# Products by halves of the tokens before each norm, and a second home for the down weights

## The chip, the cores and the metric

The kernel runs on the 8 cores of one Trainium2 chip. Every core runs the same program on 1024 tokens: cores 0 and 1 hold one latent sample each, cores 2 to 5 four prompts of 256 tokens each, and cores 6 and 7 repeat two of these. The cores exchange nothing. The metric is the time of one execution in device microseconds (us) of the slowest core; lower is better. "Engines" below are PE (matrix products), ACT (activations), DVE (elementwise work), POOL (here it mostly issues weight loads) and SP (here it issues the other transfers).

## The reference

One layer with two feed-forward blocks around a mixer, and a norm ahead of each of the three and at the end:

```python
x = x + 0.5 * g1 * _swiglu(_modulate(_rmsnorm(x, p['norm_ffn1']), sh1, sc1),
                           p['ffn1_w_gate'], p['ffn1_w_up'], p['ffn1_w_down'])
mix, s_f, s_b = _mixer(_modulate(_rmsnorm(x, p['norm_mix']), sh2, sc2), s0_f, s0_b, n_rows, p)
x = x + g2 * mix
x = x + 0.5 * g3 * _swiglu(_modulate(_rmsnorm(x, p['norm_ffn2']), sh3, sc3),
                           p['ffn2_w_gate'], p['ffn2_w_up'], p['ffn2_w_down'])
# then a final _rmsnorm(x, norm_f)
def _rmsnorm(x, w): return x * rsqrt(mean(x * x, axis=-1) + EPS) * w
def _modulate(x, shift, scale): return x * (1 + scale) + shift
def _swiglu(x, wg, wu, wd): return (silu(x @ wg) * (x @ wu)) @ wd
```

The width of the model is 1024, that of the feed-forward blocks 2816. The vectors shift, scale and gate are products of the conditioning vector with `ada_w`. The last product of `_mixer` is with `w_o`; its first one, with `w_in`, gives q, k and v (here "qkv") and others, among them 32 columns of "rows" for the decays and betas. The mean of a norm runs over all 1024 channels of a token, so a token's norm needs all output channels of the product before it, but no other token.

## The kernel before, in words

Everything lies transposed: channels on the 128 partitions, tokens along the free dimension. `xT` is the residual, 8 tiles of 128 channels by 1024 tokens in f32; `uT` is the normed and modulated input of the next products, in bf16; `hT` is the hidden layer, 22 tiles of 128 by 1024, in the arena. PSUM has 8 banks of 128 by 512 f32. Banks 0 to 5 are used as three pairs `pst[0..2]`, a pair for one output tile of 1024 tokens; banks 6 and 7 take the norm's sums. A matmul takes a 128x128 weight tile and 512 tokens, a half. The first half is tokens 0 to 511.

The order on each engine is written out by hand; engines meet at counted semaphores (`Sig.up`, `Sig.at`), and each engine runs its list strictly in order. The stages are: norm and load of x; gate and up products of block 1 (`gate_up`, L386), with four pieces of `ada` products (L354) in it; its down products (`down`, L425); qkv with its convolutions on ACT and DVE (L454, L860 and on); the DeltaNet heads; a tail that ends in the products with `w_o` (L755); gate, up and down of block 2; the final norm and the output.

A down or `w_o` stage goes over the 8 output tiles j. For each j, PE does the first half's products and then the second half's (22 matmuls a half in `down`, 8 in `w_o`), DVE adds each half onto `xT` (`x_update`, L1086), ACT squares it (`square`, L795), and PE sums the squares over channels with a matrix of ones (`norm_sum` two tiles late, L361, `norm_last`, L367). After the last tile comes the norm's chain: ACT takes Ln and Exp of each half's sums (`rstd_of`, L802 and L804), DVE multiplies each `xT` tile half by it (`apply`, L1076, two buffers `scr`), ACT adds the shift and writes `uT` (L812). All eight tiles of the first half come before those of the second. PE starts the next stage on the first half of three output tiles, then does their second half. At the end of the kernel DVE writes the normed tiles to `yT` in the arena (L1422), and SP stores each (L1501).

Weights come through a ring of four slots (`RING = 4`), in the fixed order of `chunks`. A chunk is issued by POOL as eight DMAs (L1439) which turn f32 in memory into bf16 on chip; POOL first waits until the chunk four places before it has been used. Gate and up weights of block l are 11 chunks ("gu", each for 4 output tiles of the 44), `ada` 18, down 8 a block. In the first block the order is ada 0 to 3, gu 0 to 3, ada 4 and 5, gu 4 to 6, ada 6 to 9, gu 7 to 10, down 0 to 7, then qkv and rows.

## Time and profile before

| what | us |
|---|---|
| median of 3 runs | 1296.91 |
| lowest, highest | 1294.41, 1350.66 |
| the profiled execution's own time | 1294.12 |
| its span, slowest core (core 1) | 1292.6 |
| PE busy, share of the span | 1087.3, 84% |
| DVE busy | 630.4, 49% |
| ACT busy | 502.5, 39% |
| POOL busy | 422.8, 33% |

The spans of the eight cores lie between 1287.5 and 1292.6 us. The trace was taken of one execution; its times are counted from the first instruction of the core. Where a group of instructions waited, the view names the line that released it. A busy PE is one with matmuls in flight; the granted clock (PEclk, 1.00 is 2.4 GHz, 0.50 is 1.2 GHz) says at what speed. The DMA share is that of the core's 16 DMA engines; in saturated stretches it reads slightly over 1. GB/s counts bytes as they are written on chip.

### The profile page before, as it was taken

The page shows a single profiled execution, that of the slowest core. Times are in us where ns is not written, and L with a number is a line of the kernel's source. Part 1 is how long each engine was busy: PE and PEld are TensorE (multiplying, and loading weights), DVE is VectorE, ACT ScalarE, POOL GpSimd, SP SyncE. Part 2 cuts the span into 40 slices and gives each one's busy share as a digit, 9 for nine tenths or more (in the row PEclk, how much of TensorE's full clock was granted, in tenths as well). Part 3 has the DMA queues.
Part 4 walks back from the last instruction along what each step waited for, and adds up shares of the span by engine and source line. Part 5 has one row for each costly group of instructions (what it writes and reads, how often), then busy time and mean ns, then how long its engine had stood idle before and what let it go on. Part 6 is the DMA issues. An engine that isn't in the chain of part 4 may idle for free.

```text
span 1292.6 us, 22746 instructions; the slowest of 8 cores (1287.5 to 1292.6 us)
## 1 busy us (share of the span) xinstructions
PE 1087.3 (84%) x8198; PEld 553.8 (43%) x8198; DVE 630.4 (49%) x1191; ACT 502.5 (39%) x721; POOL 422.8 (33%) x797
## 2 busy tenths in 40 slices
PE   1299949999889678888888878787889989999994
PEld 0144424444344344545353535454544434444441
DVE  4511101111778574869696877777557341111114
ACT  3311101101898745556465656465511341111111
POOL 5524362334230314141424334241513212322410
PEclk9999969999899779999999999999999989999997
DMA  9986996587472235170707163433589545664733
GB/s 199 161 109 81 135 134 75 68 131 115 67 91 26 23 48 64 33 89 14 90 16 89 21 82 37 65 47 44 74 115 197 69 60 67 79 75 45 78 35 131
DMA packets 116030, 102.77 MB, mean 80 GB/s; under 512 B 16208, under 2 KB 110672, under 8 KB 115920
## 3 DMA queue, kind: packets, MB, share of 16 engines
q0 software_dynamic: 100368, 79.94, 51.1%
q1 hardware_dynamic: 15552, 21.36, 5.1%
q8 instruction: 69, 1.13, 0.4%
q14 instruction: 41, 0.34, 0.1%
HBM read 168.57 MB, written 12.58 MB: 140 GB/s over the span
## 4 chain that ended last, share of the span: by engine, by line
PE 65%; DVE 11%; ACT 9%; issue 9%; DMA 4%; POOL 2%; DVEq 0%; ACTq 0%; POOLq 0%
PE ps L386 24%; PE ps L425 12%; PE ps L554 9%; DMA t_ring<-w_ada 3%; PE ps L372 2%; PE ps L723 2%; PE ps L755 2%; POOL t_ring L1439 2%; PE ps L454 2%; PE ps L620 2%; PE ps L612 1%; PE ps L583 1%; PE ps L580 1%; DVE t_scr L1178 1%; DVE t_arena L1260 1%
## 5 line engine op out<-in xcount | busy, mean ns | idle before, releaser
L386 PE MATMUL ps<-t_uT,t_ring 128*128 128x512 bf16 x1408 | 315.3, 387 | 16.6 <-DMA t_ring<-w_gu 6.2
L386 PEld LDWEIGHTS ps<-t_uT,t_ring 128*128 128x128 bf16 x1408 | 139.5, 99 | 191.0 <-issue 36.5
L554 PE MATMUL ps<-t_uT,t_ring 128*128 128x512 bf16 x736 | 184.6, 396 | 21.7 <-ACT t_xT L937 10.3
L1093 DVE TENSOR_TENSOR t_arena<-t_scrb,ps 128x1024 bf16<-128x1024 bf16 x44 | 53.7, 1221 | 262.9 <-PE ps L386 245.9
L425 PE MATMUL ps<-t_arena,t_ring 128*128 128x512 bf16 x704 | 153.9, 379 | 0.0
L1439 POOL DMA_DIRECT2D t_ring<-w_gu x176 | 93.1, 612 | 166.6 <-PE ps L386 95.9
L827 ACT ACTIVATE t_scrb<-ps 128x1024 bf16<-128x1024 f32 x44 | 45.1, 1024 | 263.9 <-PE ps L386 263.8
L1463 POOL COPY t_arena<-t_cb 128x256 bf16<-128x256 bf16 x80 | 44.0, 577 | 274.2 <-PE ps L620 274.2
L795 ACT ACTIVATE t_scrb<-t_xT 128x512 bf16<-128x512 f32 x64 | 37.4, 623 | 209.4 <-PE ps L361 121.0
L554 PEld LDWEIGHTS ps<-t_uT,t_ring 128*128 128x128 bf16 x736 | 68.4, 100 | 100.0 <-issue 39.0
L1439 POOL DMA_DIRECT2D t_ring<-w_down x128 | 67.7, 569 | 127.3 <-PE ps L386 84.3
L1086 DVE SCALAR_TENSOR_TENSOR t_xT<-ps,t_modx,t_xT 128x512 f32<-128x512 f32 x48 | 36.1, 751 | 148.7 <-PE ps L425 131.3
L425 PEld LDWEIGHTS ps<-t_arena,t_ring 128*128 128x128 bf16 x704 | 68.9, 98 | 83.1
L454 PE MATMUL ps<-t_uT,t_ring 128*128 128x512 bf16 x384 | 92.2, 392 | 5.9 <-ACT t_uT L812 5.6
L1439 POOL DMA_DIRECT2D t_ring<-w_ada x144 | 76.8, 623 | 49.8 <-PE ps L386 46.5
L974 ACT ACTIVATE t_arena<-ps 128x512 bf16<-128x512 f32 x80 | 44.5, 595 | 67.8 <-PE ps L612 67.4
L967 ACT ACTIVATE t_arena<-ps 128x512 f32<-128x512 f32 x64 | 37.4, 600 | 81.5 <-PE ps L584 81.4
L1260 DVE TENSOR_TENSOR t_arena<-ps,t_cb 128x512 bf16<-128x512 f32 x96 | 61.4, 681 | 8.9 <-PE ps L601 8.9
L454 PEld LDWEIGHTS ps<-t_uT,t_ring 128*128 128x128 bf16 x384 | 36.7, 99 | 51.5 <-issue 13.9
L977 ACT ACTIVATE t_arena<-ps 128x512 bf16<-128x512 f32 x96 | 52.4, 607 | 10.6 <-PE ps L620 10.6
L361 PE MATMUL ps<-t_scrb,t_cb 128*128 128x512 bf16 x56 | 19.1, 436 | 30.6 <-ACT t_scrb L795 30.4
L655 PE MATMUL ps<-t_arena,t_xT 128*128 128x128 bf16 x128 | 17.4, 217 | 31.1 <-DVE t_arena L1284 13.8
(213 smaller groups left out, 1658.7 us busy)
## 6 DMA issues: line engine op xcount, KB each, us to landing
t_ring<-w_gu POOLq DMA_DIRECT2D x176, 128.0 KB, 7.1
t_ring<-w_ada POOLq DMA_DIRECT2D x144, 128.0 KB, 7.7
t_ring<-w_down POOLq DMA_DIRECT2D x128, 88.0 KB, 4.3
t_ring<-w_cxab POOLq DMA_DIRECT2D x64, 128.0 KB, 9.7
t_ring<-w_qkv POOLq DMA_DIRECT2D x48, 128.0 KB, 8.2
t_xT<-xT SPq DMA_DIRECT2D x8, 512.0 KB, 19.3
x_s<-t_xT SPq DMA_DIRECT2D x8, 512.0 KB, 4.7
t_ring<-w_zg POOLq DMA_DIRECT2D x64, 64.0 KB, 4.3
```

What stands on the lines that cost most here:

```text
L386: i = e.matmul(ps[:, half * 512:(half + 1) * 512], lhsT=r[:, o:o + 128], rhs=uT[:, c, half * 512:(half + 1) * 512], start=(c == 0), stop=( ...
L425: i = e.matmul(pst[(44 + j) % 3][:, half * 512:(half + 1) * 512], lhsT=r[:, ft * 128:(ft + 1) * 128], rhs=hT[:, ft, half * 512:(half + 1) ...
L454: m_ = e.matmul(pst[i % 3][:, half * 512:(half + 1) * 512], lhsT=r[:, o + c * 128:o + (c + 1) * 128], rhs=uT[:, c, half * 512:(half + 1) * ...
L554: m_ = e.matmul(b, lhsT=r[:, part * 1024 + c * 128:part * 1024 + (c + 1) * 128], rhs=uT[:, c, cols], start=(c == 0), stop=(c == 7))
L795: e.activation(out=scrb[j % 2][:, c], in_=xT[:, j, c], func=AF.Square).then_inc(*nsq.up((k, j, half)))
L827: e.activation(out=scrb[ft % 2][:], in_=pst[(2 * ft) % 3][:], func=AF.Silu).then_inc(*sg.up((l, ft)))
L974: e.activation(out=blocks(Rm[d], b, d), in_=bank(2 * d + 1 - lv % 2).rearrange("p (t n b) -> p t n b", t=8, b=b), func=AF.Identity).then_i ...
L977: e.activation(out=blocks(RT[d], b, 1 - d), in_=bank(2 * d + lv % 2).rearrange("p (t n b) -> p t n b", t=8, b=b), func=AF.Identity).then_i ...
L1093: e.tensor_tensor(out=hT[:, ft, :], in0=scrb[ft % 2][:], in1=pst[(2 * ft + 1) % 3][:], op=ALU.mult).then_inc(*hm.up((l, ft)))
L1260: e.tensor_tensor(out=blocks(Mh[d], b, d), in0=bank(2 * d + lv % 2).rearrange("p (t n b) -> p t n b", t=8, b=b), in1=blocks(over(merge[d][ ...
L1439: e.dma_start(out=ring[s][:, c * width // 8:(c + 1) * width // 8], in_=src[:, c * width // 8:(c + 1) * width // 8]).then_inc(*w_in_slot[s] ...
L1463: e.tensor_copy(out=stale(Mh[d], MERGE[lv], d), in_=stale(over(identb, 8), MERGE[lv], d)).then_inc(*aside.up((h, d, lv + 1)))
```

## The change

Three things change.

First, `down` and the `w_o` stage go through all eight tiles of the first half and then all eight of the second, product m = 0 to 15 with half = m // 8, in single banks that rotate over six. The norm's sums are made per half (`half_sum`), one matmul each. ACT's and DVE's lists (`norm`, `update_and_norm`) put the first half's Ln, Exp, scaling and shift in between the second half's updates and squares. The next stage begins with the first half of six gate or up products (before: three), and in qkv with the first half of three tiles and of the row columns; then come the second halves. The final norm works in place in `xT`, which is what SP stores.

Second, since a down weight chunk is now used in both halves, all eight of a block stay on chip: `wdn`, 22528 elements a partition in the arena behind `hT`. They leave the ring and its order. POOL issues down chunk j right behind gu chunk 3 + j, with no wait of its own but that the arena is free (in block 1: the first norm's last reads; in block 2: the last `w_o` product).

Third, `w_o`'s two chunks stay in their ring slots until their second half's use, and qkv's banks are turned by one pair so that they follow the order in which the down banks come free; the row columns move from bank 7 to bank 6.

The diff, cut to its core:

```diff
+        wdn = arena[:, 22528:45056].rearrange("p (j n) -> p j n", j=8)
-        add_down(0, 0, 8)
...
-            add_chunk(("w_o", g), w_o[g], 4096, (wo_mm, g * 4 + 3))
+            add_chunk(("w_o", g), w_o[g], 4096, (wo_mm, (g * 4 + 3, 1)))
...
+        def down_bank(l, m):
+            return bank(m % 6)
+        def wo_bank(m):
+            return bank((4 + m) % 6)
+        def first_bank(n):
+            return bank((2 + n) % 6)
+        def gu_pair(n):
+            return pst[(n - 5) % 3]
...
             def gate_up(l, f0, f1):
+                if f0 == 0:
+                    for half in range(2):
+                        for n in range(6):
+                            if half:
+                                q.wait_ge(*(hm if n % 2 else sg).at((l, n // 2, 0)))
+                            elif l:
+                                q.wait_ge(*xup.at((1, 2 + n, 1)))
+                            s_ = u_mm if n % 2 else g_mm
+                            gu_half(l, n, half, first_bank(n)).then_inc(*s_.up((l, n // 2) if half else (l, n // 2, 0)))
...
+            def half_sums(k, m):
+                for n in ([6, 7] if m == 8 else [] if m in (0, 1, 9) else [m - 2]):
+                    half_sum(k, n)
             def down(l, k):
+                for m in range(16):
+                    half, j = m // 8, m % 8
+                    q.wait_ge(*ld_dn[j].at(l))
+                    if m < 6:
+                        q.wait_ge(*(hm.at((l, 20)), sg.at((l, 21)), hm.at((l, 21)))[m // 2])
+                    else:
+                        q.wait_ge(*xup.at((k, (m - 6) % 8, (m - 6) // 8)))
+                    for ft in range(NFT):
+                        q.wait_ge(*hm.at((l, ft)))
+                        i = e.matmul(down_bank(l, m), lhsT=wdn[:, j, ft * 128:(ft + 1) * 128], rhs=hT[:, ft, half * 512:(half + 1) * 512],
+                                     start=(ft == 0), stop=(ft == NFT - 1))
+                    i.then_inc(*dn_mm.up((l, j, half)))
+                    half_sums(k + 1, m)
+                half_sum(k + 1, 14)
+                half_sum(k + 1, 15)
...
             for half in range(2):
                 for i in range(3):
+                    q.wait_ge(*xup.at((0, 2 + 2 * i + half, 1)))
                     m_ = qkv_half(i, half)
...
-            row_columns()
+                row_columns(half)
...
+            def norm(k):
+                for j in range(NT):
+                    square(k, j, 0)
+                rstd_of(k, 0)
+                square(k, 0, 1)
+                square(k, 1, 1)
+                for j in range(NT):
+                    if k < 3:
+                        apply(k, j, 0)
+                    if j % 2:
+                        square(k, 2 + j // 2, 1)
+                square(k, 6, 1)
+                square(k, 7, 1)
+                rstd_of(k, 1)
+                if k < 3:
                     for j in range(NT):
+                        apply(k, j, 1)
...
+            def update_and_norm(k):
+                for j in range(NT):
+                    x_update(k, j, 0)
+                x_update(k, 0, 1)
+                x_update(k, 1, 1)
+                for j in range(NT):
+                    normed(k + 1, j, 0)
+                    if j % 2:
+                        x_update(k, 2 + j // 2, 1)
+                x_update(k, 6, 1)
+                x_update(k, 7, 1)
+                for j in range(NT):
+                    normed(k + 1, j, 1)
...
+            def load_down(l, j):
+                if l == 0:
+                    q.wait_ge(*u_done.at((0, 6, 1)))
+                    q.wait_ge(*u_odd.at((0, 7, 1)))
+                else:
+                    q.wait_ge(*wo_mm.at((7, 1)))
+                for c in range(8):
+                    e.dma_start(out=wdn[:, j, c * 352:(c + 1) * 352], in_=w_down[l][j][:, c * 352:(c + 1) * 352]).then_inc(*ld_dn[j].up(l, 16))
+
+            for j in range(NT):
+                load_to(chunk_of[("gu", 0, 3 + j)] + 1)
+                load_down(0, j)
             load_to(chunk_of[("cxab", 0)] + 1)
...
-                if i == 3:
+                if i == 1:
                     q.wait_ge(*row_mm.at("rp"))
```

`norm` is ACT's list, `update_and_norm` DVE's, `load_down` POOL's. ACT's `gate` and DVE's `up` follow: the first three pairs of tiles by halves, the others as before. `gu_half` now also waits for its chunk at each product.

## Rows read from the trace of the kernel before

**Rows 1.** The page, chain that ended last: shares by engine.
```profile
PE 65%; DVE 11%; ACT 9%; issue 9%; DMA 4%; POOL 2%; DVEq 0%; ACTq 0%; POOLq 0%
```

**Rows 2.** Waits of PE, whole span: line, releaser, us, times, longest.
```profile
PE ps L354 <- DMA t_ring<-w_ada: 21.0, 3, 10.7
```

**Rows 3.** Timeline, PE around 320: start, us, engine, line, operation, count, [idle before].
```profile
310.78 9.66 PE L425 MATMUL ps<-t_arena,t_ring 128*128 128x512 bf16 x44
320.28 1.03 PE L361 MATMUL ps<-t_scrb,t_cb 128*128 128x512 bf16 x4
...
326.96 1.20 PE L454 MATMUL ps<-t_uT,t_ring 128*128 128x512 bf16 x2 [4.32 <-ACT t_uT L812]
...
343.06 1.75 PE L482 MATMUL ps<-t_ring,t_uT 128*128 128x32 bf16 x64
```

**Rows 4.** Timeline, ACT and DVE around 320.
```profile
320.55 0.75 DVE L1086 SCALAR_TENSOR_TENSOR t_xT<-ps,t_modx,t_xT 128x512 f32<-128x512 f32 x1 [4.00 <-PE ps L425]
320.97 1.15 ACT L795 ACTIVATE t_scrb<-t_xT 128x512 bf16<-128x512 f32 x2 [8.78 <-PE ps L361]
...
322.20 1.28 ACT L802 ACT_TABLE_LOAD   x1
...
324.28 0.63 ACT L804 ACTIVATE t_rstd<-t_rstd 128x512 f32<-128x512 f32 x1
...
326.11 1.32 ACT L812 ACTIVATE t_uT<-t_scr,t_mod 128x512 bf16<-128x512 f32 x2
...
337.44 1.39 ACT L812 ACTIVATE t_uT<-t_scr,t_mod 128x512 bf16<-128x512 f32 x2 [0.29 <-DVE t_scr L1076]
...
339.86 1.11 ACT L860 ACTIVATE t_scr<-ps,t_PT 128x1024 f32<-128x1024 f32 x1 [1.03 <-PE ps L454]
```

**Rows 5.** Timeline of PE around 1030, after w_o.
```profile
1030.22 1.03 PE L361 MATMUL ps<-t_scrb,t_cb 128*128 128x512 bf16 x4
...
1035.62 1.20 PE L386 MATMUL ps<-t_uT,t_ring 128*128 128x512 bf16 x2 [3.04 <-ACT t_uT L812]
...
1040.91 23.41 PE L386 MATMUL ps<-t_uT,t_ring 128*128 128x512 bf16 x96 [0.42 <-ACT t_uT L812]
```

**Rows 6.** Timeline around 1272, the end.
```profile
1272.23 1.03 PE L361 MATMUL ps<-t_scrb,t_cb 128*128 128x512 bf16 x4
...
1277.23 10.69 DVE L1422 SCALAR_TENSOR_TENSOR t_arena<-t_xT,t_PT,t_rstd 128x512 f32<-128x512 f32 x16 [3.98 <-ACT t_rstd L804]
```

**Rows 7.** Windows: us, busy PE, PEld, DVE, ACT, POOL, granted clock, DMA, GB/s.
```profile
125.00:160.00 35.00, 35.00 (x164) 15.84 (x163) 6.11 (x5) 5.59 (x6) 16.18 (x31) 1.00 1.05 138
165.00:200.00 35.00, 18.18 (x101) 8.25 (x102) 2.53 (x4) 2.05 (x2) 19.71 (x39) 0.68 1.09 146
...
345.00:425.00 80.00, 74.23 (x470) 35.74 (x468) 64.28 (x134) 73.27 (x78) 16.91 (x32) 0.98 0.43 54
1031.00:1046.00 15.00, 9.53 (x22) 2.54 (x21) 10.52 (x16) 12.91 (x20) 4.16 (x8) 0.66 0.59 70
1046.00:1190.00 144.00, 144.00 (x669) 65.29 (x668) 26.59 (x23) 24.27 (x25) 42.33 (x80) 1.00 0.57 67
```

**Rows 8.** Windows of 5 us, the same columns.
```profile
160.00:165.00 5.00, 4.91 (x108) 3.52 (x106) 1.22 (x1) 0.26 (x1) 1.92 (x4) 1.00 0.13 13
```

**Rows 9.** Timeline of POOL: DMA issues of weights.
```profile
120.04 8.45 POOL L1439 DMA_DIRECT2D t_ring<-w_gu  x16 [9.58 <-PE ps L386]
...
163.08 4.24 POOL L1439 DMA_DIRECT2D t_ring<-w_ada  x8 [9.58 <-PE ps L386]
```

**Rows 10.** Timeline of PE at 175 to 242.
```profile
175.63 0.99 PE L354 MATMUL ps<-t_scb,t_ring 128*128 128x1 bf16 x32 [10.72 <-DMA t_ring<-w_ada]
182.81 59.50 PE L386 MATMUL ps<-t_uT,t_ring 128*128 128x512 bf16 x256 [6.18 <-DMA t_ring<-w_gu]
```

**Rows 11.** The page, DMA issues: count, KB each, us to landing.
```profile
t_ring<-w_gu POOLq DMA_DIRECT2D x176, 128.0 KB, 7.1
...
t_ring<-w_down POOLq DMA_DIRECT2D x128, 88.0 KB, 4.3
```

More of the change, by code:

```diff
@@ L250, in build_nc @@
         ld_c = [sig(f"const_in{i}") for i in range(5)]
+        ld_dn = [sig(f"down_in{i}") for i in range(8)]
         ld_x = [sig(f"x_in{i}") for i in range(8)]
@@ L297, in add_gu @@
                 add_chunk(("gu", l, f2), w_gu[l][f2], 4096, (u_mm, (l, f2 * 2 + 1)))
-        def add_down(l, j0, j1):
-            for j in range(j0, j1):
-                add_chunk(("down", l, j), w_down[l][j], 2816, (dn_mm, (l, j)))
         def add_ada(g0, g1):
@@ new lines, in gate_up, with half_sum @@
+                for n in range(max(6, 2 * f0), 2 * f1):
+                    if n < 9:
+                        q.wait_ge(*hm.at((l, n - 6)))
+                    else:
+                        q.wait_ge(*(hm if (n - 3) % 2 else sg).at((l, (n - 3) // 2)))
+                    for half in range(2):
+                        i = gu_half(l, n, half, gu_pair(n)[:, half * 512:(half + 1) * 512])
+                    i.then_inc(*(u_mm if n % 2 else g_mm).up((l, n // 2)))
+            def half_sum(k, m):
+                half, j = m // 8, m % 8
+                q.wait_ge(*nsq.at((k, j, half)))
+                e.matmul(bank(6 + half), lhsT=onesb, rhs=scrb[j % 2][:, half * 512:(half + 1) * 512], start=(j == 0), stop=(j == 7)).then_inc(*nmm.up((k, j, half)))
@@ L771, in _ @@
                 dn_out(n, range(8))
-            for j in range(NT):
-                tail(18 + j)
-                if j >= 2:
-                    norm_sum(2, j - 2)
-            norm_sum(2, 6)
-            norm_last(2)
+            for m in range(16):
+                half, j = m // 8, m % 8
+                c0 = (j % 4) * 128
+                q.wait_ge(*loaded(("w_o", j // 4)))
+                r = slot(("w_o", j // 4))
+                q.wait_ge(*(mi_b.at(5 + m // 2) if m < 6 else xup.at((1, (m - 6) % 8, (m - 6) // 8))))
+                for c in range(8):
+                    q.wait_ge(*mi_a.at(c))
+                    i = e.matmul(wo_bank(m), lhsT=r[:, c * 512 + c0:c * 512 + c0 + 128], rhs=mi[:, c, half * 512:(half + 1) * 512], start=(c == 0), stop=(c == 7))
+                i.then_inc(*wo_mm.up((j, half)))
+                half_sums(2, m)
+            half_sum(2, 14)
+            half_sum(2, 15)
             gate_up(1, 0, NFT)
@@ L784, in _ @@
             q = Lane(e)
-            def square(k, j):
-                for half in range(2):
-                    c = slice(half * 512, half * 512 + 512)
-                    if k == 0:
-                        q.wait_ge(*x_pos.at(j))
-                    else:
-                        q.wait_ge(*xup.at((k - 1, j, half)))
-                    if j >= 2:
-                        q.wait_ge(*nmm.at((k, j - 2)))
-                    e.activation(out=scrb[j % 2][:, c], in_=xT[:, j, c], func=AF.Square).then_inc(*nsq.up((k, j, half)))
@@ L806, in apply, with square @@
-            def apply(k):
-                for half in range(2):
-                    c = slice(half * 512, half * 512 + 512)
+            def square(k, j, half):
+                c = slice(half * 512, half * 512 + 512)
+                q.wait_ge(*(x_pos.at(j) if k == 0 else xup.at((k - 1, j, half))))
+                if j >= 2:
+                    q.wait_ge(*nmm.at((k, j - 2) if k == 0 else (k, j - 2, half)))
+                e.activation(out=scrb[j % 2][:, c], in_=xT[:, j, c], func=AF.Square).then_inc(*nsq.up((k, j, half)))
@@ L849, in _ @@
             for j in range(NT):
-                square(0, j)
-            rstd_of(0)
-            ffn(0, 0)
-            apply(1)
+                square(0, j, 0)
+                square(0, j, 1)
+            rstd_of(0, 0)
+            rstd_of(0, 1)
+            apply_first()
+            gate(0)
+            q.wait_ge(*hm.at((0, NFT - 1)))
+            norm(1)
             def qkv_mid(i):
@@ L1043, in _ @@
             out_rs(7)
-            for j in range(NT):
-                square(2, j)
-            rstd_of(2)
-            ffn(1, 2)
+            norm(2)
+            gate(1)
+            q.wait_ge(*hm.at((1, NFT - 1)))
+            norm(3)
         @block.vector
@@ L1467, in _ @@
                         e.tensor_copy(out=blocks(Mh[d], 64, d), in_=blocks(over(identb, 8), 64, d)).then_inc(*aside.up((h + 1, d, 1)))
-            load_to(len(chunks))
+            for j in range(NT):
+                load_to(chunk_of[("gu", 1, 3 + j)] + 1)
+                load_down(1, j)
+            for j in range(NT):
+                q.wait_ge(*ld_dn[j].at(1))
             for s in range(RING):
```

211 lines of the change are left out of this document (79 added, 132 removed).

## The prediction

> **What bounds the kernel now.** I read the chain that ended last first: PE holds 65% of it, and the 9% "issue" is mostly PE's own sequencing [rows 1]. So time is won where PE stands still or creeps, and lost where it is made to wait anew. The timeline then shows three places where it does, all at a norm. After the first down stage the last product ends at 320.28, the first qkv matmul starts at 326.96, and matmuls then come in pairs at the pace of `uT` [rows 3]. The same follows the `w_o` stage, from 1030.22 on [rows 5], and after 1272.23 PE is done and the final norm runs alone to the end [rows 6]. The windows show the price in clock as well: mean 0.66 over 1031 to 1046, against 1.00 in 1046 to 1190 [rows 7]. The waits of PE name the fourth place, loads: 21.0 us on `ada` chunks, the longest 10.7 [rows 2], followed by 6.18 on gu 7 [rows 10].
>
> Let E be the start of the norm's sums right behind the last product: 320.28, 1030.22 and 1272.23. A matmul of 512 tokens costs 0.216 us, 44 of them lie between 310.78 and 320.28 [rows 3]. The change leaves the number of matmuls as it is, one of each pair of sums included.
>
> **The chain behind the last product, as the change leaves it.** The last update runs from E + 0.27 to 1.02, the last square ends at E + 1.84 [rows 4]. Its sum and the way to ACT take some 0.45 (a matmul lasts 0.4, estimated from 9.66 us for 44 that start within 9.50), so Ln starts at E + 2.3. Exp started 0.80 behind the load's end, which is Ln and the step to it, and took 0.63 [rows 4], so Exp ends at E + 3.7. The table load of 1.28 that stood before Ln [rows 4] moves to the first half's Ln, far ahead of E: ACT does only Square, Ln, Exp and Identity from there, and at 326.11 Identity followed Exp with no load. DVE scales the first tile until E + 4.6. `uT` tiles come at 0.8 us each: 16 of them fill 326.11 to 338.83 [rows 4]. The second half's eight end at E + 4.6 + 6.4 = E + 11.0. The first half's tiles were done beside the products.
>
> **Down to qkv.** Before, ACT's first qkv work starts at 339.86, E + 19.6 [rows 4]. After, PE waits for the last square until E + 2.1, runs 24 matmuls of first halves (5.2) and half of the row columns (0.9, half of 1.75 [rows 3]) to E + 8.2, then creeps with `uT` until E + 11.0. The first tile is whole at E + 11.4. The stage behind is ACT's (73.27 busy of 80.00) more than PE's [rows 7], so what counts is ACT's start: **8.2 us** gained, and the 1 to 3 us that PE still lacks cost nothing.
>
> **w_o to gate and up.** Before, 102 matmuls (three pairs and 96) end at 1064.32 [rows 5]; the first six products are 96 of them, so they end at 1063.0, E + 32.8. After: 48 matmuls from E + 2.1 to 12.5. The second halves reuse the banks, so the first waits for the first gate's Silu. ACT is free at 11.0, loads Silu's table (1.28, by the load in rows 4) and needs some 0.6: PE restarts at 13.0 and ends at 13.0 + 10.4 = E + 23.4. **9.4 us** gained. Beside the second half's products DVE has 2 scalings and 1 update for every 2 tiles, about 2.5 us (0.8 each), 10 in all, where PE has four products and sums of 1.95 (9 x 0.216), 7.8. The 2.2 between them has the last three products as cover; if that is gone, the last update is late by up to 2.2. I take nothing, and keep 0 to 2.2.
>
> A table load costs what its row shows, 1.28: the square before it ended at 322.12, it started at 322.20, and only Ln's 0.80 lies between its end and Exp [rows 4]. The Trainium skill, page "ScalarE: Activation LUTs", section "What ACT_TABLE_LOAD costs", adds a drain of about 1.38 to each switch, 2.66 together; by that the six products would end 1.4 later and the gain here be 8.0. The trace does not show such a drain on either side of the load.
>
> **The end.** Before, 16 scalings take 10.69 from 1277.23 (0.668 each), end at 1287.92, and the span ends at 1292.6, 4.7 later and 20.4 behind E [rows 6]. After, eight remain: E + 3.8 + 5.3 + 4.7 = E + 13.8. **6.6 us** gained. In place or not makes no difference to DVE.
>
> Together 24.2.
>
> **What the loads cost.** A gu or `ada` chunk is 8 x 128 KB = 1.05 MB, a down chunk 8 x 88 KB = 0.72 MB [rows 11]. In the first block down 0 goes in behind gu 3, and down 1, 2 and 3 behind gu 4, 5 and 6, ahead of `ada` 6 to 9. That is the stretch in which the DMA engines are full: share 1.05 at 138 GB/s from 125 to 160, 1.09 at 146 from 165 to 200 [rows 7]. POOL's issue itself (4.2 us for eight, rows 9) is no bound; each down chunk adds that much, with POOL idle 9.58 before 120.04. Downs 0 and 1 fall where the engines had gaps. From 121.5 on, the queue holds gu 5 and 6, `ada` 6 to 9 and gu 7, 7.34 MB, and now down 2 and 3, 1.44 MB: 8.78 MB. At 138 GB/s that is 63.6 us, gu 7 lands at 185.1; before, PE got it at 182.81 [rows 10]. That is 2.3 later; only part of 10.4 us for two down chunks, since the engines stood at 0.13 from 160 to 165 [rows 8], where the ring let nothing go. At 146 GB/s gu 7 could land by 181.6 and nothing is lost; below nothing is excluded, as `ada` 9 still leaves at 163.08 [rows 9] with gu 7 behind it. Later, gu 10 is needed twelve products (41.4 us) after gu 7; with down 4 to 6 between there are 14.1 MB from 121.5, at 138 GB/s until 223.6, less 41.4 is 182.2: no further wait. I take 138, since that row is the same mixture of chunks: 2.3. The clock was low while PE starved (0.68 over 165 to 200) and rose a little after 182.8; the stretch at 1.2 GHz after a restart may now be anything from nothing to the 10.2 us that (1 - 0.66) x 2 x 15 gives for rows 7, so 0 to 5.1 us; I take 1, as the restart shifts by only 2.3. Cost **3.3 us**.
>
> The Trainium skill, page "HBM Reference", section "Specifications (TRN2)", gives a core about 358 GB/s with its neighbour busy; weights are read in f32, so 179 GB/s as they land. By that page gu 7 would be on time (8.78 MB take 49 us) and the loads cost nothing. The rows reach 146 with full engines, so I go by them.
>
> In the second block nothing is late. Its DMA share was 0.57 [rows 7], PE has three chunks (41 us) in the ring at E, and gu 3 and down 0 are issued at once after `w_o`. A gu and a down chunk take 12.8 us at 138 GB/s, against 13.8 for a chunk's four products. `w_o`'s slots come free later, gu 2 by some 7 us, gu 3 hardly, with over 20 us in hand. The down stage loses its ring: nothing waited there, nothing is won. SP's spills of `xT` bunch in the second half, 4.7 us apart, beside idle DMA engines. The `hm` waits, the turned banks and the row columns' early read cost nothing: the banks' earlier users are done at least one product before.
>
> **The sum.** 1294.1 (the profiled execution's own time; span 1292.6) - 24.2 + 3.3 = 1273.2. The median of the runs shown is 2.8 above that execution, the lowest 0.3; I put **1274**. About 2% is what a measurement of this kernel tells from no change, here 26 us, so the likeliest case is a gain that just misses it.
>
> **Rivals.** (1) As above, 1274, its own range 1268 to 1280: chance 0.55. (2) The loads hide wholly and the clock does not fall again beside the norms, where I counted ACT's pace alone; PE restarts are then full speed at 182.8: 1294.1 - 24.2 - 2 = 1268; chance 0.15. For it: 146 GB/s in the second row; against it: the extra 1.44 MB in a full stretch. (3) The full stretch runs at 125 GB/s, as eight cores read more at once: gu 10's 14.1 MB end at 234.3, less 41.4 is 192.9, 10.1 late, and 3 of clock: 1283; chance 0.15. (4) The qkv stage does not pass its early start on, since DVE (64.28 of 80) and ACT alternate there on loops with waits of their own: 8.2 back, 1282; chance 0.08. Against it: both are busy from their first tile on, and the stage is a chain of 24 tiles. (5) Slower. The mechanism is the same queue, gu 7 to 10 behind the downs from 121 to 230. The loss equals the gain when gu 10 lands 24.2 late: 14.1 MB in 127 us, below 111 GB/s. At 100 GB/s the loss is 38 and the time 1308. No saturated row is under 138; chance 0.05. (6) The first half's norm is not done beside the products: some wait in ACT's or DVE's list holds it until E, the 24.2 are gone and the loads stay, 1297 to 1298. Against it: it needs under 15 us in a list that has the second half's products beside it, 15.6 us in `w_o` and 39 in `down`; chance 0.02.
>
> The range 1266 to 1289 takes in 1 to 4 and leaves out 5 and 6 and the tails. Faster by over 2% means under 1271: case 2 and a fringe of 1, 0.20; slower by over 2%, above 1322.8, is the far end of 5, 0.02; within, 0.78.
>
> **What would show it.** At each of the three E's: no table load before the second half's Ln; PE's first matmul of the next stage about 2 us behind E and the six gate and up products done by E + 23; ACT's first qkv work at E + 11; the span's end at E + 14. At `ada` 8 PE waits where before it was `ada` 9, and gu 7 comes 2 to 3 us later. The prediction is wrong if gates after 185 wait for gu 8 to 10, if the last update in `w_o` is late, or if the qkv stage ends no earlier than before by what it starts.

## The result, and the profile after

The changed kernel takes 1281.6 us, median of 6 runs (1280.19 to 1282.58); the kernel before took 1297.08 in 6 runs, two of which, 1350.66 and 1352.51, fell in a slower state that one die of the chip enters now and then and are left out of the ratio. The ratio is 0.9887, 95% interval 0.9873 to 0.9902: 14.7 us less, a gain of 1.1%. The forecast was 1274 and a range of 1266 to 1289. The sign, the place and most of the gain came as worked out. The time is 7.6 longer than forecast: the interval allows a gain of at most 0.0127 of 1297, 16.5 us, where 20.9 was forecast against the profiled execution.

The chain that ended last in the kernel after, shares of the span by engine; PE's share is that of [rows 1], issue has gone from 9% to 8% and DMA from 4% to 5%:

```profile
PE 65%; DVE 10%; ACT 9%; issue 8%; DMA 5%; POOL 1%; SPq 1%; DVEq 0%; ACTq 0%; POOLq 0%
```

Now the three boundaries, in the views of [rows 3 to 6]: start in us, duration, engine, line, operation, count and, in brackets, idle time before it and what ended it. First PE and ACT of after behind the first down stage, where E, the start of the sums behind the last product, is 326.87:

```profile
326.87 0.59 PE L421 MATMUL ps<-t_scrb,t_cb 128*128 128x512 bf16 x2
328.81 0.38 PE L421 MATMUL ps<-t_scrb,t_cb 128*128 128x512 bf16 x1 [1.35 <-ACT t_scrb L802]
329.19 5.34 PE L466 MATMUL ps<-t_uT,t_ring 128*128 128x512 bf16 x24
334.36 0.96 PE L495 MATMUL ps<-t_ring,t_uT 128*128 128x32 bf16 x32
...
328.04 0.63 ACT L802 ACTIVATE t_scrb<-t_xT 128x512 bf16<-128x512 f32 x1 [4.34 <-DVE t_xT L1097]
329.29 0.69 ACT L808 ACTIVATE t_rstd<-ps,t_epsc 128x512 f32<-128x512 f32 x1 [0.62 <-PE ps L421]
330.07 0.63 ACT L810 ACTIVATE t_rstd<-t_rstd 128x512 f32<-128x512 f32 x1
...
336.66 1.39 ACT L815 ACTIVATE t_uT<-t_scr,t_mod 128x512 bf16<-128x512 f32 x2 [0.29 <-DVE t_scr L1106]
338.66 1.12 ACT L880 ACTIVATE t_scr<-ps,t_PT 128x1024 f32<-128x1024 f32 x1 [0.62 <-PE ps L466]
```

PE starts qkv 2.3 behind E, where it stood until E + 6.7 before, and has 24 matmuls in a row, the first halves. Ln stands behind the square with no table load between. The last of the second half's eight `uT` tiles is done at 338.05, E + 11.2, and ACT's first qkv work starts at E + 11.8 where it was E + 19.6 [rows 4].

The same for `w_o`, E = 1031.97 (before [rows 5]):

```profile
1031.97 0.59 PE L421 MATMUL ps<-t_scrb,t_cb 128*128 128x512 bf16 x2
...
1034.29 10.52 PE L396 MATMUL ps<-t_uT,t_ring 128*128 128x512 bf16 x48
1045.30 12.89 PE L396 MATMUL ps<-t_uT,t_ring 128*128 128x512 bf16 x59 [0.49 <-ACT t_scrb L851]
...
1041.76 1.39 ACT L815 ACTIVATE t_uT<-t_scr,t_mod 128x512 bf16<-128x512 f32 x2 [0.29 <-DVE t_scr L1106]
1043.16 1.28 ACT L851 ACT_TABLE_LOAD   x1
1044.46 1.09 ACT L851 ACTIVATE t_scrb<-ps 128x512 bf16<-128x512 f32 x2
...
1032.24 0.75 DVE L1097 SCALAR_TENSOR_TENSOR t_xT<-ps,t_modx,t_xT 128x512 f32<-128x512 f32 x1 [1.19 <-PE ps L784]
```

The x48 is the first halves' share of the first six products. PE then waits 0.49 for the first gate's Silu, at E + 13.3, and the other 48 end at 1055.8 (1045.30 + 10.5), E + 23.9, where all were done at E + 32.8. The last update, at E + 0.27, waits for PE, so DVE is not late.

The end, E = 1265.67, and the table load of this norm, which stands 34 us ahead of it beside the products (before [rows 6]):

```profile
1231.59 1.28 ACT L808 ACT_TABLE_LOAD   x1 [3.84 <-PE ps L421]
...
1265.67 0.59 PE L421 MATMUL ps<-t_scrb,t_cb 128*128 128x512 bf16 x2
...
1269.60 5.39 DVE L1109 SCALAR_TENSOR_TENSOR t_xT<-t_xT,t_PT,t_rstd 128x512 f32<-128x512 f32 x8 [2.91 <-ACT t_rstd L810]
```

Eight scalings instead of sixteen, and the span ends at 1278.7, E + 13.0, against E + 20.4.

Then the loads, which gave part of it back. PE of after in the stretch of [rows 10]:

```profile
167.54 0.99 PE L363 MATMUL ps<-t_scb,t_ring 128*128 128x1 bf16 x32 [2.09 <-DMA t_ring<-w_ada]
174.99 0.99 PE L363 MATMUL ps<-t_scb,t_ring 128*128 128x1 bf16 x32 [6.46 <-DMA t_ring<-w_ada]
182.24 0.99 PE L363 MATMUL ps<-t_scb,t_ring 128*128 128x1 bf16 x32 [6.26 <-DMA t_ring<-w_ada]
191.13 9.20 PE L396 MATMUL ps<-t_uT,t_ring 128*128 128x512 bf16 x34 [7.90 <-DMA t_ring<-w_gu]
```

Where one `ada` chunk was waited for 10.72 us, now three are, 14.8 together, and gu 7 comes at 191.13 instead of 182.81. The windows of after, in the columns of [rows 7] (us, busy PE, PEld, DVE, ACT, POOL, granted clock, DMA share, GB/s):

```profile
125.00:160.00 35.00, 35.00 (x164) 15.87 (x163) 6.11 (x5) 5.12 (x5) 26.74 (x51) 1.00 1.13 143
165.00:200.00 35.00, 12.29 (x148) 6.88 (x146) 1.34 (x3) 1.02 (x1) 34.79 (x68) 0.61 1.16 154
121.50:191.00 69.50, 46.93 (x385) 24.01 (x383) 9.23 (x11) 6.15 (x6) 55.36 (x106) 0.83 1.13 147
1031.00:1046.00 15.00, 13.15 (x61) 5.71 (x59) 7.24 (x12) 10.48 (x15) 8.45 (x16) 1.00 1.15 155
```

The DMA engines moved more than I had assumed (147 GB/s instead of 138), and still gu 7 was later. In the last row PE is busy 13.15 of 15 us at the full 2.4 GHz, where it was 9.53 at 0.66 [rows 7].

**The stretches.** Each is the median over the eight cores of the profiled execution, from start times read in the timelines. E1, E2, E3 are the three E's, and the DeltaNet stage runs from qkv's end to the first product behind it. The 28.4 us from there to `w_o` are the same in both and are left out.

| stretch, us | before | after | difference |
|---|---|---|---|
| start to first gate/up product | 62.1 | 63.6 | +1.5 |
| to the first down product | 178.6 | 183.7 | +5.1 |
| down stage to E1 | 78.13 | 78.78 | +0.65 |
| E1 to ACT's first qkv work | 19.56 | 11.79 | -7.77 |
| to qkv's end | 91.98 | 91.78 | -0.2 |
| DeltaNet stage | 538.4 | 540.1 | +1.7 |
| `w_o` to E2 | 31.31 | 31.95 | +0.64 |
| E2 to the second down stage | 163.83 | 154.91 | -8.92 |
| down stage to E3 | 78.13 | 78.78 | +0.65 |
| E3 to the end | 20.45 | 13.04 | -7.41 |

They add to -14.1; the profiled executions differ by 13.9 (1294.1 and 1280.19).

Two of the smaller differences say less than they seem to, since they compare one execution with one. In the profiled execution of before, cores 0 to 3 had a granted clock of 0.81 to 0.82 for 15 us behind gu 7, cores 4 to 7 had 1.00. Core 0, then core 4:

```profile
195.00:210.00 15.00, 15.00 (x59) 6.21 (x58) 2.44 (x2) 1.02 (x1) 4.23 (x8) 0.81 0.68 88
```

```profile
195.00:210.00 15.00, 14.89 (x69) 6.76 (x70) 2.44 (x2) 3.00 (x3) 4.23 (x8) 1.00 0.78 98
```

The stretch to the first down product was 179.1 to 180.1 on the first four cores and 176.3 to 178.2 on the others, whose median is 177.3. And four other runs below have the loads of after up to that point (e2, e3, e8, e9): there the same stretch took 182.0, 181.7, 181.3 and 179.5, so 183.7 is the longest of five. Against 177.3 the five are 4.3 longer in the mean, 2.2 to 6.4 over the runs.

### The profile page after: what moved, and what is told of

The parts are those of the page before. It is cut to its first block, busy times and chain, and to the rows that moved or that the text cites. A ratio compares the mean times of both kernels' runs of the same rounds, so it can differ in the third digit from the quotient of the medians.

```text
span 1278.7 us, 22846 instructions; the slowest of 8 cores (1274.2 to 1278.7 us)
## 1 busy us (share of the span) xinstructions
PE 1078.8 (84%) x8198; PEld 553.1 (43%) x8198; DVE 631.0 (49%) x1197; ACT 505.4 (40%) x727; POOL 422.5 (33%) x797
## 4 chain that ended last, share of the span: by engine, by line
PE 65%; DVE 10%; ACT 9%; issue 8%; DMA 5%; POOL 1%; SPq 1%; DVEq 0%; ACTq 0%; POOLq 0%
PE ps L396 24%; PE ps L438 12%; PE ps L569 10%; DMA t_ring<-w_gu 3%; PE ps L381 3%; PE ps L738 2%; PE ps L784 2%; DMA t_xT<-xT 2%; PE ps L635 2%; PE ps L627 1%; PE ps L598 1%; PE ps L595 1%; PE ps L466 1%; DVE t_scr L1218 1%; PE ps L616 1%
## 5 line engine op out<-in xcount | busy, mean ns | idle before, releaser
L396 PE MATMUL ps<-t_uT,t_ring 128*128 128x512 bf16 x1408 | 308.4, 382 | 13.7 <-DMA t_ring<-w_gu 13.2
L396 PEld LDWEIGHTS ps<-t_uT,t_ring 128*128 128x128 bf16 x1408 | 138.4, 98 | 182.2 <-issue 19.6
L569 PE MATMUL ps<-t_uT,t_ring 128*128 128x512 bf16 x736 | 184.3, 396 | 22.1 <-ACT t_xT L957 10.3
L1138 DVE TENSOR_TENSOR t_arena<-t_scrb,ps 128x1024 bf16<-128x1024 bf16 x38 | 46.4, 1221 | 228.4 <-PE ps L396 228.4
L438 PE MATMUL ps<-t_arena 128*128 128x512 bf16 x704 | 156.2, 379 | 0.0
L855 ACT ACTIVATE t_scrb<-ps 128x1024 bf16<-128x1024 f32 x38 | 38.9, 1024 | 250.9 <-PE ps L396 250.9
L1471 POOL DMA_DIRECT2D t_ring<-w_gu x176 | 94.3, 622 | 126.4 <-PE ps L396 54.6
L802 ACT ACTIVATE t_scrb<-t_xT 128x512 bf16<-128x512 f32 x64 | 39.3, 627 | 182.0 <-DVE t_xT L1097 167.6
L438 PEld LDWEIGHTS ps<-t_arena 128*128 128x128 bf16 x704 | 68.9, 98 | 83.1
L466 PE MATMUL ps<-t_uT,t_ring 128*128 128x512 bf16 x384 | 88.6, 383 | 1.2 <-ACT t_uT L815 0.9
L1489 POOL DMA_DIRECT2D t_arena<-w_down x128 | 69.9, 695 | 4.4 <-ACT t_uT L842 2.6
L1471 POOL DMA_DIRECT2D t_ring<-w_qkv x48 | 25.4, 571 | 124.9 <-PE ps L466 101.0
## 6 DMA issues: line engine op xcount, KB each, us to landing
t_xT<-xT SPq DMA_DIRECT2D x8, 512.0 KB, 19.6
```

What stands on the lines that cost most here:

```text
L396: i = e.matmul(ps, lhsT=r[:, o:o + 128], rhs=uT[:, c, half * 512:(half + 1) * 512], start=(c == 0), stop=(c == 7))
L438: i = e.matmul(down_bank(l, m), lhsT=wdn[:, j, ft * 128:(ft + 1) * 128], rhs=hT[:, ft, half * 512:(half + 1) * 512], start=(ft == 0), stop ...
L466: m_ = e.matmul(pst[(i + 2) % 3][:, half * 512:(half + 1) * 512], lhsT=r[:, o + c * 128:o + (c + 1) * 128], rhs=uT[:, c, half * 512:(half ...
L569: m_ = e.matmul(b, lhsT=r[:, part * 1024 + c * 128:part * 1024 + (c + 1) * 128], rhs=uT[:, c, cols], start=(c == 0), stop=(c == 7))
L802: e.activation(out=scrb[j % 2][:, c], in_=xT[:, j, c], func=AF.Square).then_inc(*nsq.up((k, j, half)))
L1138: e.tensor_tensor(out=hT[:, ft, :], in0=scrb[ft % 2][:], in1=gu_pair(2 * ft + 1)[:], op=ALU.mult).then_inc(*hm.up((l, ft)))
```

## The experiments

Ratios are against the kernel before, measured beside each run (its medians there were 1296.1, 1294.5 and 1293.1, so that times of different experiments compare by their ratios). A difference from the changed kernel is the difference of the two ratios times 1296, and carries both intervals, some 2.5 us each way, for e6 3.2.

**Is the gain the overlap?** `e3_no_overlap` keeps the change but does both halves' norm behind the last product, at all three boundaries. ACT's list is shown; DVE's is changed in the same way.

```diff
-                for j in range(NT):
-                    square(k, j, 0)
-                rstd_of(k, 0)
...
+                for half in range(2):
+                    for j in range(NT):
+                        square(k, j, half)
+                rstd_of(k, 0)
+                rstd_of(k, 1)
+                if k < 3:
+                    for half in range(2):
+                        for j in range(NT):
+                            apply(k, j, half)
```

> The changed kernel with its products by halves, but ACT's and DVE's lists put every update and square ahead of both halves' Ln, Exp, scaling and shift, so no norm work lies beside the second half's products. Theory (the gain is the overlap): each of the three boundaries goes back to what it was, 7.8 + 8.9 + 7.3 = 24 longer less what six first halves still save at the gate products (1 to 2), so 1281.6 + 22 = 1304. Rival (the gain comes from the order by halves itself, fewer table loads and denser PE work): less than half of that comes back, under 1293.

Measured: 1305.15, ratio 1.0066 (1.0052 to 1.008), 23.2 more than the changed kernel. The stretches behind the three E's are 20.06, 163.76 and 19.85, those of before within 0.6. ACT and PE of this run, in the timeline behind the first down stage:

```profile
327.39 1.28 ACT L808 ACT_TABLE_LOAD   x1
328.69 0.69 ACT L808 ACTIVATE t_rstd<-ps,t_epsc 128x512 f32<-128x512 f32 x1
...
332.15 1.20 PE L466 MATMUL ps<-t_uT,t_ring 128*128 128x512 bf16 x2 [4.25 <-ACT t_uT L815]
333.82 1.25 PE L466 MATMUL ps<-t_uT,t_ring 128*128 128x512 bf16 x2 [0.47 <-ACT t_uT L815]
```

The table load, PE's wait for the first `uT` and the pairs are back. Halves without the overlap gain nothing: the gain comes with the norm work beside the products, and the table load that leaves the chain with it is part of that.

**Each boundary alone.** `e8_no_overlap_w_o` and `e9_no_overlap_first` do this at one boundary only (in ACT's list `k == 2` in e8 and `k == 1` in e9, in DVE's `k == 1` and `k == 0`); e8's edit in ACT's list:

```diff
             def norm(k):
+                if k == 2:
+                    for half in range(2):
+                        for j in range(NT):
+                            square(k, j, half)
+                    rstd_of(k, 0)
+                    rstd_of(k, 1)
...
+                    return
```

> The changed kernel with the overlap taken away at one place, the norm behind w_o: there all updates and squares come ahead of both halves' Ln, Exp, scaling and shift; the other two boundaries keep it. Theory (each boundary's gain is its own): the stretch from the last w_o product to the down products of block 2 goes from 154.9 back to about 163.8, everything else stays: 1281.6 + 8.9 = 1290.5. Rival (the boundaries share it, by clock or by loads that then come earlier): the time moves by less than 6 or more than 12.

> The changed kernel with the overlap taken away at the first norm only, the one ahead of qkv. Theory (each boundary's gain is its own, and the DeltaNet stage of the changed kernel is 1.7 longer than before only by how its pauses fall against the clock): from the last down product to ACT's first qkv work 20.0 again instead of 11.8, that is +8.2; the stretch from the last qkv product to the first dn_out product either stays at 540 to 542 (time 1290) or goes back to the 538.4 of the kernel before if the long pause is what sets the clock's phase (time 1287 to 1288). Rival (PE bounds qkv, not ACT, so the early start is not passed on): the loss is under 4.

Measured at `w_o`: 1286.38, ratio 0.9935 (0.9918 to 0.9951), 6.2 more than the changed kernel. The stretch from E2 to the down stage is 163.67, 8.76 longer, as expected; the kernel's time rose by 2.5 less than that, and less than the 8.9 expected. In the profiled execution the start and the gates of the first block, which the edit doesn't touch, were 1.3 and 2.5 shorter than in after and the DeltaNet stage 1.6 longer, so this is the scatter of these stretches. PE of this run, E = 1028.63:

```profile
1033.79 0.38 PE L396 MATMUL ps<-t_uT,t_ring 128*128 128x512 bf16 x1 [2.83 <-ACT t_uT L815]
...
1038.80 31.53 PE L396 MATMUL ps<-t_uT,t_ring 128*128 128x512 bf16 x132 [0.42 <-ACT t_uT L815]
```

At the first norm: 1286.01, ratio 0.9944 (0.993 to 0.9958), 7.4 more. E1 to ACT's first qkv work is 20.11, 8.3 longer, and the stretch to qkv's end 1.2 longer. So the qkv stage passes on ACT's early start, all of it within the interval: had it not (rival 4), this run would have cost nothing.

**What do the loads cost, and why?** `e2_loads_only` is the kernel before with the eight down weights on chip and the change's order of loads; halves and norms stay as before.

```diff
-        add_down(0, 0, 8)
...
-                    q.wait_ge(*loaded(("down", l, j)))
+                    q.wait_ge(*ld_dn[j].at(l))
...
-                    r = slot(("down", l, j))
+                    r = wdn[:, j, :]
...
+            for j in range(NT):
+                load_to(chunk_of[("gu", 0, 3 + j)] + 1)
+                load_down(0, j)
```

> The kernel before, with only the down weights on chip and their loads where the change put them; products, norms and their order are those of before. It measures the loads' cost by itself. Theory: gu 7 comes 6 to 8 us late and the time is 1297 + 6 = 1303. The prediction's own figure for the same term gives 3.3, so 1300. Rival (the loads cost nothing, the gain is short because the halves give less than 24): 1297.

Measured: 1299.46, ratio 1.003 (1.0019 to 1.0042): 3.9 us, 2.5 to 5.4. The prediction's 3.3 lies in that; the theory I held after reading the two traces, 6 to 8, was too big. Its gates (from the first product to the first down product) are 182.0, 3.4 longer than before and 4.7 longer than on cores 4 to 7 of before, so the loads cost about this without the halves too.

`e1_downs_late` is the changed kernel with all eight down loads of the first block behind gu 10, so that none is in the full stretch:

```diff
+            load_to(chunk_of[("gu", 0, 10)] + 1)
             for j in range(NT):
-                load_to(chunk_of[("gu", 0, 3 + j)] + 1)
                 load_down(0, j)
```

> The changed kernel with one thing moved: all eight down chunks of block 1 are issued behind gu 10, not each behind gu 3 + j. Theory (the down chunks ahead of ada 6 to 9 and gu 7 are what made gu 7 late): gu 7's first product starts at about 183 us, as in the kernel before, not at 190; down 0 still lands before the down stage. Time 1281.6 - 6 = 1275 to 1276. Rival (gu 7 was late because the first gate product itself started 1 to 3 us later in every core and the rest is the chip's read rate of that run): gu 7 stays at 188 or later and the time within 1.5 of 1281.6. A second rival (late downs land after PE needs them): gu 7 is early, but PE waits on down chunks in the down stage and the time is 1280 or more.

Measured: 1276.86, ratio 0.9853 (0.9839 to 0.9866), 4.4 less than the changed kernel. PE of this run:

```profile
179.61 0.99 PE L363 MATMUL ps<-t_scb,t_ring 128*128 128x1 bf16 x32 [11.06 <-DMA t_ring<-w_ada]
187.18 3.14 PE L396 MATMUL ps<-t_uT,t_ring 128*128 128x512 bf16 x7 [6.57 <-DMA t_ring<-w_gu]
```

One `ada` wait of 11 and one of 6.6 for gu 7, as before the change. This run's first product stands at 65.27 against 62.04 in the kernel before, so gu 7 comes 121.9 behind it, before 120.8, after 126.9 (medians over the cores 120.6, 119.95 and 126.35).

`e6_downs_early` keeps the chunks' order and moves downs 0 to 3 into the gaps before 125: still ahead of `ada`, but no longer in the full stretch.

```diff
-            for j in range(NT):
-                load_to(chunk_of[("gu", 0, 3 + j)] + 1)
-                load_down(0, j)
+            for name, j0, j1 in ((("gu", 0, 3), 0, 2), (("ada", 5), 2, 3), (("gu", 0, 4), 3, 4),
+                                 (("gu", 0, 7), 4, 5), (("gu", 0, 8), 5, 6), (("gu", 0, 9), 6, 7), (("gu", 0, 10), 7, 8)):
+                load_to(chunk_of[name] + 1)
+                for j in range(j0, j1):
+                    load_down(0, j)
```

> The changed kernel's chunk order, with downs 0 and 1 behind gu 3, 2 behind ada 5 and 3 behind gu 4 (before ada 6 to 9 all the same, but in the stretch where the DMA engines had gaps), 4 to 7 behind gu 7 to 10 as in the change. Theory (the cost is that downs 2 and 3 stand in the full stretch from 121 us on, not that they come before the ada chunks): gu 7 back to 183 to 185, time as e1_downs_late, 1277. Rival (any 2.9 MB ahead of gu 7 makes it late, or downs 4 to 6 between gu 8 to 10 cost too): 1280 to 1282.

Measured: 1276.45, ratio 0.9862 (0.9842 to 0.9882), 3.2 less than the changed kernel. PE of this run:

```profile
175.28 0.99 PE L363 MATMUL ps<-t_scb,t_ring 128*128 128x1 bf16 x32 [10.28 <-DMA t_ring<-w_ada]
183.22 7.00 PE L396 MATMUL ps<-t_uT,t_ring 128*128 128x512 bf16 x19 [6.94 <-DMA t_ring<-w_gu]
```

gu 7 is 120.7 behind the first product (median over the cores 120.1), that of the kernel before. The difference in time is just as large as its interval; the place of gu 7 is clear. So what costs is bytes in the full stretch, not a down load ahead of `ada` as such.

**Can the stall itself be taken away?** The kernels before and after wait some 17 and 23 us for `ada` 6 to 9 and gu 7: four chunks in a row on which PE spends 0.9 us each. `e4_spread` puts them between gu 7 to 10 and the downs behind gu 8, 9 and 10.

```diff
-        add_ada(6, 10)
-        add_gu(0, 7, 11)
+        add_gu(0, 7, 8)
+        add_ada(6, 7)
+        add_gu(0, 8, 9)
+        add_ada(7, 8)
+        add_gu(0, 9, 10)
+        add_ada(8, 10)
+        add_gu(0, 10, 11)
...
-                load_to(chunk_of[("gu", 0, 3 + j)] + 1)
+                load_to(chunk_of[("gu", 0, 8 + min(j // 2, 2))] + 1)
```

> The changed kernel with ada 6 to 9 no longer in one piece ahead of gu 7: order gu 7, ada 6, gu 8, ada 7, gu 9, ada 8 and 9, gu 10, and down chunks 0 and 1 behind gu 8, 2 and 3 behind gu 9, 4 to 7 behind gu 10. Theory (a ring of four chunks cannot cover four chunks in a row that hold only 0.9 us of PE work each, so PE stands 17 us at 165 to 190 whatever the down chunks do): the stand disappears, with it a stretch at 1.2 GHz; time 1275.5 - 18 = 1257, range 1254 to 1262. Rival (the bytes bound this stretch, not the ring): PE waits the same time spread over gu 8, 9 and 10, and the time stays above 1270.

Measured: 1276.17, ratio 0.9841 (0.9825 to 0.9857). The forecast of 1257 missed by 19, and the time is where the rival had it, above 1270: the bytes still bound the stretch. PE's timeline of this run, and its windows:

```profile
210.07 0.94 PE L368 MATMUL ps<-t_scb,t_ring 128*128 128x1 bf16 x32 [2.79 <-DMA t_ring<-w_ada]
219.67 0.99 PE L368 MATMUL ps<-t_scb,t_ring 128*128 128x1 bf16 x32 [8.67 <-DMA t_ring<-w_ada]
226.61 16.48 PE L401 MATMUL ps<-t_uT,t_ring 128*128 128x512 bf16 x64 [5.94 <-DMA t_ring<-w_gu]
...
80.00:125.00 45.00, 45.00 (x266) 21.25 (x265) 8.36 (x10) 6.32 (x7) 15.96 (x31) 1.00 0.66 77
190.00:225.00 35.00, 19.20 (x173) 9.87 (x171) 4.00 (x5) 2.43 (x3) 35.00 (x69) 0.80 1.17 152
```

The stall moved from 165 to 207. The engines were at 0.66 before 125 and full from 190 on, where four down chunks, 2.9 MB or 19 us at 152 GB/s, now lay ahead of gu 10. Two edits follow, each taking these bytes out of it. `e5_spread_early` loads down 0 to 3 in the early gaps (as e6 does) and the rest behind gu 10; `e7_spread_late` loads all behind gu 10. The chunks' order is e4's.

> Order of chunks as in e4_spread (gu 7, ada 6, gu 8, ada 7, gu 9, ada 8 and 9, gu 10), but the down chunks out of the way: 0 and 1 behind gu 3, 2 behind ada 5, 3 behind gu 4, where the DMA engines stood at a share of 0.3 to 0.9 from 80 to 125 us, and 4 to 7 behind gu 10. Theory (in e4_spread PE stood at 207 to 226 because downs 0 to 3, 2.9 MB or 20 us at 145 GB/s, lay ahead of ada 8 and 9 and gu 10): the stand shrinks to under 3 us, the down stage starts at 223 to 226 instead of 240, and the time is 1276.2 - 15 = 1261, range 1257 to 1265. Rival (all bytes from 121 us on bound the stretch, so less in the queue only moves the stand): down stage at 235 or later, time above 1271.

> Order of chunks as in e4_spread, all eight downs behind gu 10. By the theory of e5_spread_early the gate products run without a stand and the down stage could start at 224, but down 0 to 7 then come 5 us apart from about 206 to 246, just ahead of PE's 4.75 us a product from 224 on: 1261 to 1264. Rival (the last downs come too late): waits in the down stage of 5 us or more, 1266 to 1270.

Measured: 1262.25, ratio 0.9749 (0.9735 to 0.9764), and 1262.79, ratio 0.9759 (0.9744 to 0.9773). Of the waits one is left in each, for gu 10 behind the pair `ada` 8 and 9, 5.6 us where e5 was expected to keep under 3; first e5's row, then e7's:

```profile
214.29 15.33 PE L401 MATMUL ps<-t_uT,t_ring 128*128 128x512 bf16 x62 [5.59 <-DMA t_ring<-w_gu]
```

```profile
214.50 15.83 PE L401 MATMUL ps<-t_uT,t_ring 128*128 128x512 bf16 x62 [5.58 <-DMA t_ring<-w_gu]
```

The down stage waited for no weight in e7, though all of them are issued behind gu 10. `e10_ada_last` takes the last wait away: gu 10 ahead of `ada` 8 and 9, which stand right before the down stage, with downs 4 to 7 behind `ada` 9. PE's wait until DVE has read the sums of `ada` 6 to 9 from bank 7 moves from the down stage's start to its product m = 9, ahead of the second half's first norm sum, which takes that bank.

```diff
-        add_ada(8, 10)
         add_gu(0, 10, 11)
+        add_ada(8, 10)
...
                     half, j = m // 8, m % 8
+                    if l == 0 and m == 9:
+                        q.wait_ge(*mod_done.at(6))
```

> e5_spread_early with gu 10 ahead of ada 8 and 9, these two last, right before the down products, and the wait for their sum moved to the first product that shares their bank's turn. Theory (in e5_spread_early PE still waits about 5.6 us for gu 10 in the slow cores, as ada 8 and 9 lie ahead of it): the down stage starts 3 to 5 us earlier than 229.5 and the time is 1258 to 1260. Rival (ada 9 and down 0 then come late instead): 1262 or more.

Measured: 1255.71 (1255.23 to 1257.5), ratio 0.9718 (0.9704 to 0.9732), the fastest of all: 36.5 us under the kernel before and 21.9 under the changed one. That is also below the 1258 to 1260 expected: the gates took 158.9 where e5's took 164.9, 6.0 less instead of 3 to 5. PE of this run and its window:

```profile
191.91 27.79 PE L401 MATMUL ps<-t_uT,t_ring 128*128 128x512 bf16 x125
219.53 1.74 PE L368 MATMUL ps<-t_scb,t_ring 128*128 128x1 bf16 x64
221.35 14.19 PE L445 MATMUL ps<-t_arena 128*128 128x512 bf16 x64
...
200.00:225.00 25.00, 24.82 (x171) 12.18 (x172) 4.31 (x6) 3.07 (x3) 25.00 (x49) 1.00 1.18 155
```

No bracket of a DMA stands behind any of the rows, the down stage starts at 221.35 (after: 248.09), and PE is at 1.00 of its clock while the DMA engines are full.

## Why the prediction came out as it did

**The chains behind E held.** 8.2, 9.4 and 6.6 were forecast, 24.2; the stretches behind E gave 7.77, 8.92 and 7.41, 24.1. In points: PE's first qkv matmul E + 2.3 (forecast 2), last `uT` E + 11.2 (11.0), ACT's first qkv work E + 11.8 (11.4), PE's restart in `w_o` E + 13.3 (13.0), six products E + 23.9 (23.4), the end E + 13.0 (13.8; the eight scalings took 5.39 as against 5.3, what follows them 3.7 instead of 4.7). At the table load the square, Ln and Exp rows of [rows 4] had put its price at 1.28. In after it starts 0.01 behind the last `uT` (1043.15) and Silu 0.02 behind its end, so it cost 1.28, and the restart is 0.3 late. The Trainium skill, page "ScalarE: Activation LUTs", section "What ACT_TABLE_LOAD costs", adds a drain of about 1.38 to it; here there was none on either side of the load, so the measurement decides.

**A term left out: what E is.** I measured gains from E and took E's own place as unchanged. In the new order three more of the sixteen sums stand ahead of the last product: 3 x 0.216 = 0.65 at each boundary, 2.0 together. This is the one step of the prediction that failed without any scatter: the down stages took 78.78 instead of 78.13 in every run with halves. Net, the boundaries gave 22.2. "The change leaves the number of matmuls as it is" was right; that the same ones lie on either side of E was not.

**The loads' term came out somewhat larger, and its parts otherwise.** Forecast 3.3 (2.3 for gu 7, 1 of clock); measured 4.4 by e1, give or take 2.5, and 3.9 by e2, 2.5 to 5.4. Both intervals hold 3.3, so the sum isn't refuted; its parts are read from the traces. gu 7 came 6.4 late in after (median over cores, from the first product on: 126.35 against 119.95), and 4.4, 4.4, 4.0 and 2.1 late in e2, e3, e8 and e9, which have the same loads: 4.3 in the mean, not 2.3. Behind gu 7 the gates took 57.35 in after, and before 57.05 on the cores at full clock (58.3 over all eight, with the 0.81 of cores 0 to 3 in it), so the clock cost 0.3 where I took 1.

What the count of bytes missed is how a chunk comes in. In after gu 7 was issued 105.1 behind the first product, just as before. Seven eighths of it had landed 3.5 later than before (121.25 against 117.8), and the last eighth came 4.2 behind them where it was 1.8 (medians over the cores; an eighth stands for one of the chunk's eight DMAs, but their landings are counted at one semaphore, so they don't tell which DMA came last). From issue to landing of these eighths, shortest, median and longest, on the slowest core of before, of after and of e6:

```profile
DMA to landing us min/median/max: 7.9/9.4/11.7
```

```profile
DMA to landing us min/median/max: 8.8/10.8/18.0
```

```profile
DMA to landing us min/median/max: 7.9/9.3/12.1
```

On core 3 of after, the slowest, seven eighths were in by 185.6, about where the 8.78 MB had put the whole chunk, 185.1; the last came at 191.0. Summing bytes up to a chunk gives no such tail, and the engines had moved 147 x 69.5 us = 10.2 MB from 121.5 until then, where before it was 127 GB/s over 61.5 us, 7.8 MB, and I counted 8.78 and 7.34.

It is tempting to say that the chunks behind gu 7 took its time, as down 4 and gu 8 were issued at once behind it. e6 has them there too, and in it gu 7 came on time, its last eighth 2.3 behind the others. POOL of e6:

```profile
167.32 4.30 POOL L1471 DMA_DIRECT2D t_ring<-w_gu  x8
171.47 4.37 POOL L1489 DMA_DIRECT2D t_arena<-w_down  x8
175.62 4.43 POOL L1471 DMA_DIRECT2D t_ring<-w_gu  x8
```

So it takes downs 2 and 3 in the full stretch to make gu 7 late; why the tail then grows stays open.

**Where PE waits.** I named `ada` 8 instead of `ada` 9. It was 7, 8 and 9, 2.1, 6.5 and 6.3, and then gu 7. No gate after it waited, as forecast.

**The rivals.** The loads hidden wholly (1268): not borne out, they cost about 4 (e1, e2). A full stretch at 125 GB/s (1283): its time is within 1.4 of what came, by luck, as the rate was 143 to 154 and no gate behind gu 7 waited. A slower kernel, at under 111 GB/s, is out by the same rows. The Trainium skill, page "HBM Reference", section "Specifications (TRN2)", gives a core about 358 GB/s when both cores of a pair stream; each bf16 byte that lands is two bytes read, so that is an estimate of 179 landed. The best window of weight loads shown here is 155, in after and in e10. The qkv stage that keeps the gain: refuted by e9. The norm not beside the products (1297 to 1298): refuted by the rows, and e3 shows that its price was too low, 1305; halves alone are 4.7 worse than e2 (0.0036 of 1296), not level.

**What is left of the 6.8 between 20.9 and 14.1.** In this pair of executions: 2.0 from E, 1.8 from the loads, 1.5 from the start, 1.7 from the DeltaNet stage, the rest within 0.2. Only the 2.0 stands in every run; the other three are of the size of the scatter, and that the forecast missed by just their sum says nothing of its terms. The start's stretch was anything from 61.3 to 63.7 in e1 to e9, which all do the same until then, so it is scatter. The DeltaNet stage has the same code in both. Windows of it, as long as the two medians, on the slowest core of before and then of after:

```profile
431.80:970.20 538.40, 438.55 (x4823) 259.89 (x4824) 378.20 (x812) 287.24 (x458) 180.81 (x336) 0.96 0.43 57
```

```profile
430.40:970.60 540.20, 439.71 (x4820) 259.95 (x4821) 378.76 (x812) 287.13 (x458) 180.67 (x336) 0.95 0.43 57
```

The other engines' busy time is the same to 0.6 us, the granted clock 0.95 instead of 0.96, and PE was at its 1.2 GHz level for 44 to 48 us of it before and 51.2 to 54.6 after, over the cores. Kernels with the long pause ahead of qkv (before, e2, e3, e9) took 538.4 to 539.3, most without it (after, e1, e6, e7, e8) 540.1 to 541.7, but e4, e5 and e10, without it, 538.4, 539.2 and 538.9. Core by core the two don't go together either: in after, cores with 51.2 us at 1.2 GHz took from 538.2 to 542.0. So neither the pause nor the clock is shown to be the reason, and whether the change brings the longer stage on stays open.

## What to carry to other kernels

Where a norm stands between two stages of products, split the tokens in halves and do the first half's norm beside the second half's products: 22 us here over three such places. The price is what must stay on chip for it: place those loads by the time at which the DMA engines have gaps, not by where they are used; 1.44 MB in a full stretch cost some 4 us (e1, e2), and in a gap it did not delay gu 7 (e6). Before tuning such loads, look at chunks in a row on which the engine spends far less than they take to land: interleaving the four `ada` chunks gave 12 us on top of late down loads with one wait left (e1 to e7, 0.0094 of 1296) and 17 with none left and half of the down loads early (e1 to e10, 0.0135), but under 2 where down loads still lay in the full stretch (e4 against e1).
